# One core, mixer stage: a one-column exponential behind the third query's copy, transposes ahead of two query products, gate copies ahead of the norm's squares

## What was changed

Three edits, each in both layers. At `x_` 1 and 3 the transposes of that step are issued ahead of the wait for the key copies and of the query. A one-column Exp from a tile of ones into a spare column of `half` is added to ACT's list. In ACT's `beside` the gate's copy goes ahead of the square, behind an added wait for `y_sum`.

```diff
             for x_ in range(40):
-                if x_ < 5:
-                    if x_ in (1, 3):
-                        keys_out(2 + x_ // 2)
-                    else:
-                        query_out(x_ + 2)
+                if x_ in (1, 3):
+                    turn(x_)
+                    keys_out(2 + x_ // 2)
                     query(x_ + 3, 6)
-                turn(x_)
+                elif x_ < 5:
+                    query_out(x_ + 2)
+                    query(x_ + 3, 6)
+                if x_ not in (1, 3):
+                    turn(x_)
                 if x_:
                     values(x_ - 1)
...
             top(2, 6)
+            a_.activation(half[:, 7:8], ones[:, 0:1], ACT.Exp)
...
                 if 0 <= t < NL:
+                    until(a_, l, "y_sum", t + 1)
+                    gate_copy(a_, l, t, 0)
                     gn_square(a_, l, NT + t)
-                    gate_copy(a_, l, t, 0)
```

## The computation

```python
mla_o  = attend(q, k, v, MLA_SCALE)          # 8 heads, softmax over keys
rwkv_o = (sum over directions of head_groupnorm(y) + bonus) * gate
gate   = jax.nn.sigmoid(zg) @ lw['rwkv_g_up']
ret_o  = sum over directions of head_groupnorm(o) * g2
mixed  = concatenate([mla_o, rwkv_o, ret_o]) @ lw['w_out']
```

## Baseline

| | us |
|---|---|
| three runs, median (lowest to highest) | 3071.2 (3064.94 to 3076.24) |
| the profiled execution's own time | 3069.34 |
| its span, first to last instruction | 3067.5 |
| PE busy / DVE busy / ACT busy in that span | 2918.9 / 2167.0 / 1296.2 |
| mean granted TensorE clock (1 is full) | 0.977 |

### Its profile

How to read it: one execution, slowest core, us unless ns; L and a number is a source line. 1 busy time by engine, 2 the same in 40 slices (tenths; PEclk the granted TensorE clock), 3 DMA queues, 4 the chain that set the end, 5 groups by cost and what they waited for, 6 DMA issues and landing times.

```text
span 3067.5 us, 62386 instructions
## 1 busy us (share of the span) xinstructions
PE 2918.9 (95%) x26152; PEld 2611.5 (85%) x26152; DVE 2167.0 (71%) x3223; ACT 1296.2 (42%) x2165; POOL 416.6 (14%) x465
## 2 busy tenths in 40 slices
PE   6989999999988899999999999999998989999998
PEld 5989978996777789898789998789876777999986
DVE  3987676756666669876869776867567767787635
ACT  3135445235543441453542554532354435345434
POOL 1000101002333220001110001110022433100100
PEclk8999999999999899999999999999998999999999
DMA  5522444410000245124443224444010004322234
GB/s 229 200 78 95 145 153 157 163 60 27 30 5 14 99 144 181 67 83 161 155 163 127 83 83 179 145 170 142 28 52 7 3 13 156 114 69 83 83 122 173
DMA packets 92915, 325.10 MB, mean 106 GB/s; under 512 B 10288, under 2 KB 13936, under 8 KB 77296
## 3 DMA queue, kind: packets, MB, share of 16 engines
q1 hardware_dynamic: 92656, 321.39, 29.5%
HBM read 318.05 MB, written 3.31 MB: 105 GB/s over the span
## 4 chain that ended last, share of the span: by engine, by line
PE 80%; DVE 11%; issue 3%; ACT 2%; DMA 2%; POOL 0%; SPq 0%; ACTq 0%; DVEq 0%; POOLq 0%
PE PS L2672 21%; PE PS L2606 21%; PE PS L2719 19%; PE PS L2616 3%; PE PS L812 2%; PE PS L1584 2%; PE PS L836 1%; PE PS L1563 1%; DMA wo<-in_wo 1%; PE PS L759 1%; DVE wo_lo L3131 1%; PE PS L1576 1%; ACT wo_hi L2838 1%; DMA wm<-in_wm 1%; PE PS L824 1%
## 5 line engine op out<-in xcount | busy, mean ns | idle before, releaser
L2606 PE MATMUL PS<-h_hi,wi_hi 128*128 128x384 f32 (+2 forms) x1632 | 407.2, 311 | 12.1 <-issue 12.1
L2719 PE MATMUL PS<-wo_hi,a_hi 128*128 128x512 f32 x968 | 391.2, 404 | 17.6 <-DVE wo_lo L3131 11.0
L2606 PE MATMUL PS<-h_lo,wi_hi 128*128 128x384 f32 (+2 forms) x1632 | 404.2, 310 | 0.0
L2606 PE MATMUL PS<-h_hi,wi_lo 128*128 128x384 f32 (+2 forms) x1632 | 404.1, 310 | 0.0
L3131 DVE TENSOR_TENSOR wo_lo<-wo,wo_hi 128x1024 fp32r<-128x1024 f32 x208 | 255.7, 1229 | 190.6 <-ACT wo_hi L2838 189.8
L2719 PE MATMUL PS<-wo_hi,a_lo 128*128 128x512 f32 x968 | 378.4, 391 | 0.0
L2719 PE MATMUL PS<-wo_lo,a_hi 128*128 128x512 f32 x968 | 378.1, 391 | 0.0
L2838 ACT ACTIVATE wo_hi<-wo 128x1024 fp32r<-128x1024 f32 x208 | 220.6, 1060 | 302.6 <-PE PS L2719 208.8
L3191 DVE TENSOR_TENSOR part_lo<-wi,part_hi 128x512 fp32r<-128x512 f32 x378 | 255.7, 690 | 105.5 <-ACT part_hi L2872 102.2
L2872 ACT ACTIVATE part_hi<-wi 128x512 fp32r<-128x512 f32 x378 | 236.5, 630 | 192.2 <-PE PS L2672 118.5
L2672 PE MATMUL PS<-h_hi,part_hi 128*128 128x320 f32 x864 | 269.1, 312 | 10.3 <-DVE part_lo L3191 10.0
(11 more groups left out here) (370 smaller groups left out, 5833.4 us busy)
## 6 DMA issues: line engine op xcount, KB each, us to landing
wi<-in_wi SPq DMA_DIRECT2D x88, 1024.0 KB, 4.8
wo<-in_wo SPq DMA_DIRECT2D x176, 512.0 KB, 3.2
wm_in<-in_wm SPq DMA_DIRECT2D x104, 512.0 KB, 4.1
wi<-in_win SPq DMA_DIRECT2D x24, 1024.0 KB, 5.2
wo<-in_wout SPq DMA_DIRECT2D x32, 512.0 KB, 3.3
wm_out<-in_wm SPq DMA_DIRECT2D x24, 512.0 KB, 4.3
wm<-in_wm SPq DMA_DIRECT2D x4, 2048.0 KB, 17.5
wq<-in_wq SPq DMA_DIRECT2D x2, 1024.0 KB, 4.7
```

The costliest lines, as they stand in the source:

```text
L2606: mm = pe.matmul(PSF[0:cols, at:at + GW[g]], st, h[:, k, GA[g]:GA[g] + GW[g]], start=(k == 0 and q == 0), stop=(k == KD - 1 and q == 2))
L2719: mm = pe.matmul(PS[:, OUT_BANK[t] + half, :], a, w[:, (V0(n) + b) % 2, kk, :], start=(u == 0 and kk == 0 and q == 0), stop=True, skip_gro ...
```

## On the chip

Change in run time: -0.34%.

The changed kernel takes 3060.91 us (median of 11 executions, 3058.25 to 3065.29) against 3071.86 (11 executions, 3064.94 to 3081.07) for the kernel before on the same chip: ratio 0.9966, interval 0.9957 to 0.9975. That is a gain of 10.4 us, 7.7 to 13.2. The forecast was 3065.5 in a range of 3057 to 3073, with 5.6 us of gain. The time lies in the range; the gain is nearly twice the sum.

A forecast was written before the change was run, and what follows sets the result against it. PE, with 80% of the chain of waits, was taken to bound the kernel; 2.5 (exponential) + 0.8 (transposes) + 2.3 (gate's copy) = 5.6 us off 3071.2 gave 3065.6, predicted as 3065.5, range 3057 to 3073.

The forecast's parts named there:

- What bounds it: PE carries 80% of the chain of waits; the change can shorten about ten idle times of 1 to 2 us.
- The exponential, 2.5 us: At each mixer's first exponential, the table load moves into ACT's idle time: 1.2 us gained in the first, 1.28 second.
- The transposes, 0.8 us: At attention steps 1 and 3 of both mixers, scores start 0.2 us sooner, limited by ACT's copy; bounds 0 and 3.4.
- The gate's copy, 2.3 us: In the last solve, PE's product waits less for the gate's copy: 1.05 us gained in the first mixer, 1.26 second.
- The sum, 5.6 us: Over both mixers, the three edits add to 2.5 + 0.8 + 2.3 us, later work moving along; chance 0.62.
- The rival of a higher clock: Shorter idle times in the last solve keep the clock up: 11.2 us gained in all, 3060.0; chance 0.13.
- The prediction's own sign of being wrong: Wrong if stretches between the changed places also change length, or if the table load still follows the bias.
- The slower rival: Low clock reaches the output projection in both mixers, costing 14.5 us against 5.6 won: 3080.1; chance 0.08.
- The range: Whole kernel: 3057 to 3073 us, leaving out the higher clock's far end and most of the slower case.

The follow-up runs named there:

- e4: The kernel before, unchanged, timed and profiled once more as a second sample; ratio 1.0000 (0.9987 to 1.0012) to the kernel before.
- e2: The kernel before with only the transposes of steps 1 and 3 moved ahead of the query; ratio 0.9989 (0.9976 to 1.0001), 3.4 us faster.
- e7: The kernel before with ten filler transposes ahead of PE's waits for the gate's copy at tiles 1 and 2; ratio 0.9995 (0.9984 to 1.0007).
- e1: The kernel before with only the one-column exponential added; ratio 0.9982 (0.9971 to 0.9994) to the kernel before, 5.5 us faster.

## Review

### Why the prediction was right, and where it was not

*What bounds it.* Right: the change lives in idle times of 1 to 2 us at ten places. At the last solve DVE's chain takes their place where the clock is high.

*The exponential, 2.5 us.* Right in mechanism and size: 1.16 us in the first mixer, where I had 1.2, and 1.43 in the second, where I had 1.28; there 0.28 of it is the later start of the load. The one-column activation took 0.20 us, and nothing waited for it. The Trainium skill's drain of about 1.38 us beside each load (ScalarE: Activation LUTs, "What ACT_TABLE_LOAD costs") isn't seen: the load starts 0.01 us behind the copy and ends 0.02 ahead of the one-column exponential.

*The transposes, 0.8 us.* Right: 0.24 us at each step, four of them 1.0, limited by ACT's copy as the prediction said, far from its upper bound of 3.4.

*The gate's copy, 2.3 us.* This step failed in its mechanism. PE's idle times shrank as forecast: 0.33 and 0.52 in the first mixer, 0.43 and 1.08 in the second. But that 1.05 and 1.26 us pass on to the output projection holds only with the low clock of the profiled execution. At the high clock DVE's sum comes 15.30 us behind tile 0's product without the edit and 15.31 with it, and the gain is nothing. The length of the stretch does not test it: from the first level product to the first output product it went from 33.87 to 30.32 (997.01 to 1027.33) and from 31.06 to 29.86 (2506.15 to 2536.01), but the kernel before, profiled again (e4), has 29.48 in the first mixer, and e2, without this edit, 29.61 in the second. Means over kernels with and without this edit are 38.0 and 38.6 for 990 to 1030, 38.3 and 39.1 for 2505 to 2543: 1.4 together against the forecast 2.3, with a scatter of 36.7 to 41.1.

*The sum, 5.6 us.* This is the other step that failed. It took work behind the changed places as merely moved along, so that a us saved at full clock is a us, and the measured gain is 10.4, with 7.7 as its lower bound. The places themselves give about 5. The rival of a higher clock had the measured size, 11.2, but not its reason: I put it at the last solve's idle times, and in e7, which filled those, the products ran at the high clock and DVE's sum came no sooner. The surplus goes, as far as one profile each can tell, with lumps behind the first exponential in the second mixer, at the attention's end, and in the solves near 900 us. The prediction's own sign of being wrong, that stretches between the changed places change length too, did show. But it shows between two executions of the kernel before as well (2209 to 2260: 51.1 and 52.7), so it needs several profiles of each kernel. What makes the clock fall later or less often isn't settled: it goes with the early load in the executions at hand.

*The slower rival.* In the changed kernel's profile the low clock did not reach the output projection: its first product takes 0.50 us in both mixers, as in the earlier trace rows.

*The range* held, since it was widened for a higher clock. The median of 3060.9 lies nearer to that rival's 3060.0 than to the forecast 3065.5, so that it fell inside is in part luck.

### What to carry to other kernels

A table load behind a wait costs its length when that wait ends; one column of the next function, issued where ACT is idle anyway, takes it out, and what gets through is limited by the idle time of the engine that comes next (here DVE: 1.16 of 1.28 in the first mixer). Before counting an idle time as a gain, ask whether it is there at both levels of the clock: DVE's 1.27 us stood only where PE's product ahead of it was slow. Where the clock falls and rises inside a kernel, read each edit by its stretch at equal clock, which repeats to 0.02 us, and use the medians for the sum. A small shift ahead of a stretch at low clock may cost more than itself (some 3 us for 1.2 here, in few executions), and no single profile shows it, so profile several.

### What was unexpected

The scatter between executions of one kernel goes with the clock: over the 35 executions of the kernel before beside e1, time and mean granted clock have a correlation of -0.74, and the two stretches of attention without low clock (740 to 819, 2260 to 2329) agree to 0.02 us in all profiles, the delay taken off. The kernel before ran from 3064.9 to 3081.1, the changed kernel from 3058.3 to 3065.3, in eleven executions each. The low clock came behind idle times of about 2 us in one place (2.05 us, then 2.76 instead of 1.46 for the keys), in four executions of seven, once behind 1.77 us, and in none of twelve places behind 0.49 us or less with the early load; but also in the solves near 900 us, behind small products with gaps of 0.2 to 0.4 us. The Trainium skill (TensorE: Matmul & The Clock Gate, "What's actually happening") says that the number of slow matmuls differs between runs of one kernel. These traces agree, and add its price here: 1.5 to 8 us in one stretch.
